# Two halves per weight chunk: 4 KB runs in place of 8 KB runs in a weight-streaming encoder layer

### Which function is being tuned?

```python
def encoder_layer(h, p_l, ...):
    proj = rmsnorm(h, g_pre_mix) @ w_in          # 2048 -> qa ka va qb kb vb gate_a gate_b
    ...
    ya = neighbourhood_attention(qa, ka, va, rpb) @ w_branch_a
    yb = gqa_attention(qb, kb, vb) @ w_branch_b
    mix = (jax.nn.sigmoid(gate_a) * ya + jax.nn.sigmoid(gate_b) * yb) @ w_out
    h = h + rmsnorm(mix, g_post_mix)
    g, u = jnp.split(rmsnorm(h, g_pre_ffn) @ w_ffn_in, 2, axis=-1)
    h = h + rmsnorm((jax.nn.silu(g) * u) @ w_ffn_out, g_post_ffn)
    e = p_l @ w_ple
    return h + rmsnorm(jax.nn.sigmoid(h @ w_ple_gate) * e, g_ple)
```

### What does the change do?

The chunks but for the last three are stored as two halves of 512 KB, each with 4 KB per partition. The DMA of a chunk stays one instruction of 1 MB into the same slot, but its source and destination now have a middle dimension of two pieces, so that a partition's 8 KB come from two places 512 KB apart. The tiles of the last three chunks are stored in a tensor of their own, each tile contiguous (256 KB), where before a tile was 2 KB out of every 8 KB.

```diff
+PIECES = 2
...
                 elif which < CHUNKS - TAIL:
-                    sp.dma_start(raw[:, slot], weights[which]).then_inc(raw_landed[slot], 16)
+                    sp.dma_start(raw[:, slot].rearrange("p (a b) -> p a b", a=PIECES),
+                                 weights[which].rearrange("a p b -> p a b")).then_inc(raw_landed[slot], 16)
                 else:
                     for i in range(SUBS):
-                        sp.dma_start(raw[:, slot, tail_cols(i)], weights[which][:, tail_cols(i)]).then_inc(
+                        sp.dma_start(raw[:, slot, tail_cols(i)], tail_weights[tail_tile(which, i)]).then_inc(
                             tail_landed[tail_tile(which, i)], 16)
...
-        "weights": weights,
+        "weights": lay(weights[:CHUNKS - TAIL].reshape(-1, P, PIECES, SUBS * N // PIECES).transpose(0, 2, 1, 3)),
+        "tail_weights": lay(weights[CHUNKS - TAIL:].reshape(TAIL, P, SUBS, N).transpose(0, 2, 1, 3).reshape(-1, P, N)),
```

More of the change, by code:

```diff
@@ L150, in core_constants, with build @@
             "col_mask": mask}
-def build(nc, x_win, x_rest, x_own, x_tok, p_own, gain_cols, gain_rows, gains_qk, rpb, weights, rope_q, rope_k,
+def build(nc, x_win, x_rest, x_own, x_tok, p_own, gain_cols, gain_rows, gains_qk, rpb, weights, tail_weights, rope_q, rope_k,
           col_mask, ident, y):
```

### What did one profiled run look like?

One profiled execution on the slowest core, in us unless ns is written; L12 is line 12 of the kernel. 1 busy time (PEld: TensorE's weight loads), 2 busy tenths in 40 slices (PEclk: granted clock), 3 DMA queues, 4 the chain that ended last, 5 costly groups with the idle time before them and its releaser, 6 DMA issues.

```text
span 826.1 us, 5388 instructions; the slowest of 8 cores (817.9 to 826.1 us)
## 1 busy us (share of the span) xinstructions
PE 576.1 (70%) x2254; PEld 177.9 (22%) x2254; DVE 114.6 (14%) x172; ACT 87.6 (11%) x159; POOL 25.8 (3%) x28
## 2 busy tenths in 40 slices
PE   2467999999757669576566656666666685656784
PEld 0112444444211112121111111111111121111221
DVE  1142032220002211121001011011010000000313
ACT  2100011110311101121000011010010000000222
POOL 2520000000000000000000000000000000000001
PEclk9699999999988998989999999999999989999998
DMA  8999999999999999999999999999999999999982
GB/s 253 240 330 344 340 335 341 335 337 337 338 291 332 341 334 335 340 336 332 333 339 338 337 332 332 336 337 339 332 344 340 338 337 337 335 335 337 338 291 78
DMA packets 41280, 267.10 MB, mean 323 GB/s; under 512 B 6812, under 2 KB 7324, under 8 KB 9320
## 3 DMA queue, kind: packets, MB, share of 16 engines
q1 hardware_dynamic: 41176, 266.63, 96.7%
q10 hardware_dynamic: 80, 0.13, 0.1%
HBM read 266.22 MB, written 0.52 MB: 323 GB/s over the span
## 4 chain that ended last, share of the span: by engine, by line
DMA 75%; PE 19%; SPq 4%; DVE 0%; ACT 0%; issue 0%; DVEq 0%; POOL 0%
DMA raw<-weights 75%; PE bank L851 10%; PE bank L856 8%; SPq L362 2%; SPq L359 1%; SPq L349 1%; PE bank L962 1%; PE bank L885 0%; DVE out_t L809 0%; PE bank L939 0%; PE bank L926 0%; SPq L347 0%; PE bank L907 0%; ACT shift L433 0%; ACT ka_t L466 0%
## 5 line engine op out<-in xcount | busy, mean ns | idle before, releaser
L856 PE MATMUL bank<-raw,h_s 128*64 128x512 f32 x832 | 204.0, 612 | 101.0 <-DMA raw<-weights 100.4
L856 PE MATMUL bank<-raw,own_s 128*64 128x512 f32 x384 | 96.4, 641 | 48.0 <-DMA raw<-weights 47.9
L856 PE MATMUL bank<-raw,hid_s 128*64 128x512 f32 x352 | 87.2, 621 | 47.9 <-DMA raw<-weights 47.9
L856 PEld LDWEIGHTS bank<-raw,h_s 128*64 128x64 f32 x832 | 52.6, 138 | 243.4 <-DMA raw<-weights 177.5
L433 ACT COPY shift<-bank 64x512 f32<-64x512 f32 x58 | 33.6, 582 | 588.8 <-PE bank L856 588.8
L851 PE MATMUL bank<-raw,win_s 128*128 128x512 f32 x160 | 72.3, 595 | 1.1 <-DMA raw<-weights 1.1
L856 PEld LDWEIGHTS bank<-raw,own_s 128*64 128x64 f32 x384 | 26.1, 143 | 112.5 <-DMA raw<-weights 59.3
L856 PE MATMUL bank<-raw,att_s 128*64 128x512 f32 x128 | 33.8, 656 | 21.2 <-DMA raw<-weights 21.2
L856 PEld LDWEIGHTS bank<-raw,hid_s 128*64 128x64 f32 x352 | 22.2, 140 | 112.7 <-DMA raw<-weights 82.3
L856 PE MATMUL bank<-raw,mix_s 128*64 128x512 f32 x128 | 34.0, 670 | 12.1 <-DMA raw<-weights 11.5
L851 PEld LDWEIGHTS bank<-raw,win_s 128*128 128x128 f32 x160 | 30.0, 190 | 38.9 <-issue 36.9
(11 more groups left out here) (142 smaller groups left out, 225.8 us busy)
## 6 DMA issues: line engine op xcount, KB each, us to landing
raw<-weights SPq DMA_DIRECT2D x247, 1024.0 KB, 33.8
raw<-weights SPq DMA_DIRECT2D x12, 256.0 KB, 15.0
raw<-x_win SPq DMA_DIRECT2D x1, 1024.0 KB, 14.8
raw<-x_rest SPq DMA_DIRECT2D x1, 1024.0 KB, 18.6
raw<-x_own SPq DMA_DIRECT2D x1, 512.0 KB, 5.7
h<-x_tok SPq DMA_DIRECT2D x1, 512.0 KB, 36.7
rope_kt<-rope_k SPq DMA_DIRECT2D x1, 256.0 KB
bias<-rpb SPq DMA_DIRECT2D x16, 16.0 KB
```

What stands on the lines that cost most here:

```text
L856: ins = nc.tensor.matmul(bank[half, acc_bank(a)], stationary[NAMES[u]][:, k], moving, start=k < 2, stop=ends)
```

### What were the times without the change?

| what | value |
|---|---|
| time, median of 3 runs | 820.87 us (816.65 to 821.22) |
| the profiled execution: its time, its span | 827.93 us, 826.1 us |
| spans of the eight cores | 817.9 to 826.1 us |
| DMA queue of SyncE, share of the 16 engines' span | 96.7% |
| read from HBM by this core | 266.22 MB, mean 323 GB/s over the span |
| GB/s in the 40 slices of the page, third to 38th slice | 291 to 344 |
| DMA packets | 41280, of which 9320 under 8 KB |
| TensorE matmul, weight load | busy 70%, 22% |
| VectorE, ScalarE, GpSimd | busy 14%, 11%, 3% |
| the chain that ended last | DMA 75%, TensorE 19%, SyncE's queue 4% |
| a chunk of 1 MB, issue to landing | 33.8 us (median of 247) |

### What did the forecast say?

The prediction took the weight stream, limited by the memory all cores share, to bound the kernel almost from end to end. Its sum was 820.9 us less a few us for a slightly better flow: 815 us, range 797 to 828.

### What happened to the run time?

Change in run time: +1.9%.

The changed kernel takes 836.1 us (median of 4 runs, 835.22 to 836.82) against 821.05 us of the kernel before on the same chip: the ratio is 1.0192, 95% interval 1.0165 to 1.0219, 15 us slower. The page of after follows core 0, with a span of 833.4 us, where that of before followed core 7 with 826.1 us.

The account below looks back on a forecast made before the run.

Parts of the forecast that it names:

- The weight stream bounds the kernel: Almost end to end: mid-stream, 16 DMA engines always have a packet in work, 336 GB/s; TensorE is busy 63.55 of 100 us.
- An engine could do a 4 KB run in some 154 ns, it has 195, so a cost per run has 40 ns to hide in: Mid-stream: 195 ns of engine time per 4 KB run at 336 GB/s, some 154 at the end's pace; about 40 ns spare.
- the term of the sum that left the middle of 790 us hardly changed: Middle of the stream, 790 us: should hardly move, since a cost per run has about 40 ns to hide in.
- The pace at the end: End of stream, DMA share 0.70: a chunk every 2.46 us, late engines at about 1.27 times their mid-stream pace.
- The steady rate is a limit of the memory that all cores draw on: Mid-stream: the 336 GB/s were read as a limit of the shared memory, not of the engines.
- The strongest way to slower: Whole stream: each run's fixed cost shows, 10 ns of 195 on half the runs, 2.5%, 840 us; slower had chance 0.16.
- At the start 1 to 3 us may be lost, at the end up to 3.3 us gained: Start: 1 to 3 us added if small constants' issue meets a limit on outstanding runs; end: part of 3.3 us evened out.

### Why the prediction missed

The main cause: 4 KB runs double the packets of the weight stream, every packet costs its DMA engine about 9 ns beside its bytes, and the engines, with a DMA share of 0.99 to 1.00 in mid-stream, have no idle time to take that from. The median packet of 8 KB took 309 ns and that of 4 KB 159 ns; the mean cost of 8 KB rose from 389 to 2 x 198 = 396 ns, the stream fell from 335-337 to 330-331 GB/s on all cores, and the kernel went from 821.05 to 836.1 us. With 8 KB runs left alone and 9 packets of 9 ns, which move 4 bytes each, added per chunk and engine, the kernel took 2.46% longer; with 2 KB runs it took 5.9% longer; with only the new storage of the last three chunks and 8 KB runs it took 1.0002 of the time before.

- "The weight stream bounds the kernel": right. The share of the DMA engines is full before and after, and the time moved as the rate did: by an estimate 266 MB at 336 and at 330 GB/s are 792 and 807 us.
- "An engine could do a 4 KB run in some 154 ns, it has 195, so a cost per run has 40 ns to hide in": this is the step that failed, and with it the term of the sum that left the middle of 790 us hardly changed: the 235 MB in the middle took 12 us longer on the mean of the cores in the two traces. The pace at the end was read rightly as the engine's own (the median packet of 4 KB took 159 ns, 5 more than the 154). But 195 ns is an average, and hardly a run takes it: 82% of the 4 KB packets take the engine's own 159 ns or hardly more, and the rest sit in long pauses (a tenth take over 305 ns, and a tenth of the 8 KB packets over 605). What a packet takes above its median, called a pause here, hardly shrinks where there are more packets: per 8 KB it was 77 to 80 ns over the eight cores at runs of 8 KB, 74 to 78 at 4 KB, and 70 to 79 at 2 KB on another chip. So the fixed cost adds to the pauses, but for a few ns, instead of hiding in them.
- "The steady rate is a limit of the memory that all cores draw on": only half of it. Below 424 GB/s (16 engines x 8192 bytes in 309 ns) the stream is held by the pauses. They were gone when the share had fallen to 0.70 at the end of the stream before (34 packets of 8 KB, median and mean 309 ns); what makes them wasn't tested. The engines' own time makes up the other 309 of 389 ns, and it is not free. A limit of the memory alone would have kept the rate when only packets inside SBUF were added; with them 328 to 332 GB/s came, on a chip where 8 KB runs with at most 7 chunks in flight had 339 to 341.
- "The strongest way to slower: each run's fixed cost shows through, 10 ns of 195 on half the runs, 840 us": this was the mechanism, nearly in its size, though its 10 ns rested on no row that it cites; 9 ns were measured. Halving the runs adds 247 x 8 = 1976 packets to each engine; at 9 ns they are 17.8 us, and 15 us were measured. A slower kernel had been given a chance of only 0.16.
- "At the start 1 to 3 us may be lost, at the end up to 3.3 us gained": neither carries the result. The weights follow the bias rows at 29.4 us instead of 30.2. Towards the end the slowest core of after keeps 326 and 299 GB/s where that of before had 298 and 235. On the mean of the eight cores the time behind the first 255 MB fell from 51.3 to 49.5 us in these two executions; whether finer runs did that wasn't isolated.
- A rival cause that the prediction did not name: chunks landed 23.0 us after their issue instead of 33.8, which looks like a stream that runs shallow. With 8 KB runs and at most 7 chunks in flight (21.6 us to landing) the kernel took 1.0012 of the time before: no cause. The distance of the halves isn't one either: 12 KB apart instead of 512 KB, the kernel still took 1.0166 of it.

The Trainium skill, "DMA: Bandwidth & Descriptors", section "Why small descriptors are slow (HBM only)", names a fixed cost per packet of about 3 cycles, and finds joining descriptors worth it only up to 256 B. The trace agrees that there is a fixed cost; here it measured 9 ns, the packets inside SBUF had it too, and between runs of 4 and 8 KB it still made 1.9% of the time, where the measurement decides. Section "Bandwidth" of the same page of the Trainium skill has 425 GB/s for a load of 16 MB by one core, and the 424 GB/s worked out from the median packet of 8 KB here (309 ns, 16 engines) agree with it.

### What carries over to other kernels?

Where a stream holds the DMA engines busy all the time, count packets as well as bytes: at the 9 ns for each and 75 ns per 2 KB measured here, halving runs of 8 KB cost 1.9% of the kernel's time and quartering them 5.9%, and small transfers on the same queue cost their packets too. A rate below the engines' best pace is not yet room to hide work in: look at the spread of the packets' times, and if most run at the best pace and a few take far longer, as here, expect each packet's cost to count nearly in full. A shorter time from issue to landing says how much is queued, and whether that matters is seen from the DMA share.

### What did the runs show of the hardware that was not expected?

- The time of an undisturbed packet is linear in its size: 9 ns for 4 bytes, 84 for 2 KB, 159 for 4 KB, 309 for 8 KB.
- What packets take above that in mid-stream is nearly the same for the same bytes: per 8 KB 77 to 80 ns over the cores with one packet, 74 to 78 with two, 70 to 79 with four (on another chip). It was gone at the end of the stream before, where the DMA share was 0.70: 34 packets of 8 KB with a mean of 309 ns.
- With more packets per chunk fewer chunks stood between issue and landing: 33.8 us at 8 KB runs, 23.0 at 4 KB, 17.4 at 2 KB, and 19.6 with 8 KB runs and the small packets added, although the ring has 13 slots in all of them. How the queue sets this wasn't tested.
